# Two-bit bisection with its follow-up work in later attention steps, in-step softmax scaling, and key/query norms inside the projection, in a two-layer decoder kernel on one core

## The diff under test

- Projection: the convolution of the decode tokens and the state transposes move from behind the last weight block to the first blocks behind the q/k/v ones. The squares of q and k, their sums, root, reciprocal, and the spread and multiplication that scale to unit length move from the delta-net block into the later weight blocks. The bias table and its store move behind the first tile's first parts.
- Bisection: each of 16 rounds tries three candidates at once and settles two bits (31 in all). Three predicated copies keep one.
- What was the block behind the attention (marks, ranks, one-hot tiles, 256 small matmuls, the trip of the slots through memory) goes into steps 16 to 28 of the attention, the one-hot tiles in four chunks of 64 columns. Only the trip back, one transpose and two copies stand behind the steps.
- Both attentions: VectorE scales the probabilities of step i at the end of step i.

```diff
-        silu_done = sem0("silu_done")
+        silu_done, g_l2s, g_l2p, g_l2r, g_l2d = (sem0(n) for n in ("silu_done", "g_l2s", "g_l2p", "g_l2r", "g_l2d"))
...
+            squares, norms = oT[:, 6:8], oT[0:40, 5]
+            IN_STATE, IN_TAIL, IN_SQ, IN_ROOT, IN_SPREAD = JAB + 1, JAB + 3, JAB + 5, JAB + 10, JAB + 12
...
-                    act.wait_ge(conv_T, 1)
-                    nc.scalar.activation(dec_in[:, :, :, 0:3],
...
-                    act.wait_ge(conv_T, 2)
...
+                        if n == IN_STATE + 1:
...
+                        if n == IN_TAIL + 1:
+                            act.wait_ge(conv_done, 4 * 12 + 1)
...
+                        if IN_SQ <= n < IN_SQ + 4:
+                            for m in (2 * (n - IN_SQ), 2 * (n - IN_SQ) + 1):
+                                if m >= 2:
+                                    act.wait_ge(g_l2p, m - 1)
+                                nc.scalar.activation(squares[:, m % 2], qkvT[:, m], ACT.Square).then_inc(g_l2s, 1)
+                        if n == IN_ROOT:
+                            act.wait_ge(g_l2p, 8)
+                            nc.scalar.activation(halves(norms), halves(PS[2][0:40, :])[:, :, :HALF], ACT.Sqrt,
+                                                 bias=vec[0:40, EPSC:EPSC + 1]).then_inc(g_l2r, 1)
...
+                        if n == IN_TAIL:
+                            dve.wait_ge(conv_out, 2 * 12 + 1)
...
+                        if n == IN_ROOT + 1:
+                            dve.wait_ge(g_l2r, 1)
+                            nc.vector.reciprocal(norms, norms).then_inc(g_l2r, 1)
+                        if IN_SPREAD < n <= IN_SPREAD + 8:
+                            m = n - IN_SPREAD - 1
+                            dve.wait_ge(g_l2p, 9 + m)
+                            nc.vector.scalar_tensor_tensor(halves(qkvT[:, m]), halves(qkvT[:, m]), 0.125 if m < 4 else 1.0,
+                                                           halves(PS[2 + m % 2][:, :])[:, :, :HALF], ALU.mult, ALU.mult)\
+                                .then_inc(g_l2d, 1)
...
+                        if n == IN_STATE:
...
+                        if n == IN_TAIL:
...
+                        if IN_SQ < n <= IN_SQ + 4:
+                            if n == IN_SQ + 1:
+                                pe.wait_ge(conv_Tout, 2)
+                                pe.wait_ge(const_in, 16 * 6)
+                            for m in (2 * (n - IN_SQ - 1), 2 * (n - IN_SQ - 1) + 1):
+                                pe.wait_ge(g_l2s, m + 1)
+                                at = 38 - (2 * m if m < 4 else 32 + 2 * (m - 4))
+                                for s in range(2):
+                                    mm = nc.tensor.matmul(PS[2][0:40, 512 * s:512 * s + HALF], cst["pick"][:, at:at + 40],
+                                                          squares[:, m % 2, s * HALF:(s + 1) * HALF], start=m == 0, stop=m == 7)
+                                mm.then_inc(g_l2p, 1)
+                        if IN_SPREAD <= n < IN_SPREAD + 8:
+                            m = n - IN_SPREAD
+                            if m == 0:
+                                pe.wait_ge(g_l2r, 2)
+                            if m >= 2:
+                                pe.wait_ge(g_l2d, m - 1)
+                            r = 0 if m < 4 else 32
+                            for s in range(2):
+                                mm = nc.tensor.matmul(PS[2 + m % 2][:, 512 * s:512 * s + HALF], sel_h[r:r + 8, 8 + m % 4, :],
+                                                      norms[r:r + 8, s * HALF:(s + 1) * HALF], start=True, stop=True)
+                            mm.then_inc(g_l2p, 1)
...
-                    pe.wait_ge(b_in, 32)
-                    for s in range(2):
-                        mm = nc.tensor.matmul(PS[3][32:32 + H, 512 * s:512 * s + BAND // 2], rb,
-                                              onehot[:, s * BAND // 2:(s + 1) * BAND // 2], start=True, stop=True,
-                                              tile_position=(64, 32))
-                    mm.then_inc(tk_bias, 1)
-                    for m in range(8):
-                        pe.wait_ge(g_l2s, m + 1)
-                        at = 38 - (2 * m if m < 4 else 32 + 2 * (m - 4))
-                        for s in range(2):
-                            mm = nc.tensor.matmul(PS[2][0:40, 512 * s:512 * s + HALF], cst["pick"][:, at:at + 40],
-                                                  oT[:, m % 2, s * HALF:(s + 1) * HALF], start=m == 0, stop=m == 7)
-                        mm.then_inc(g_l2p, 1)
-                    pe.wait_ge(g_l2r, 2)
-                    for m in range(8):
-                        if m >= 2:
-                            pe.wait_ge(g_l2d, m - 1)
-                        r = 0 if m < 4 else 32
-                        for s in range(2):
-                            mm = nc.tensor.matmul(PS[m % 2][:, 512 * s:512 * s + HALF], sel_h[r:r + 8, 8 + m % 4, :],
-                                                  norms[r:r + 8, s * HALF:(s + 1) * HALF], start=True, stop=True)
-                        mm.then_inc(g_l2p, 1)
                     pe.wait_ge(g_rows, 7)
-                    pe.wait_ge(g_l2d, 8)
                     def prepare(t, part):
                         n, c0 = rows_of(t), P * t
...
-        BITS = 31
...
-        Z, ge = sb("Z", [P, NS, 33], scope=LD), sb("ge", [P, NS, 33], scope=LD)
-        cnt = sb("cnt", [P, NS], BF16, LD)
+        Z, ge = sb("Z", [P, NS, 33], scope=LD), sb("ge", [P, 3, NS, 33], scope=LD)
+        cnt = sb("cnt", [P, 3, NS], BF16, LD)
         onesb = sb("onesb", [P, P], BF16, LD)
-        cur, cand, bit, keep = (sb(n, [P, NS], I32, LD) for n in ("cur", "cand", "bit", "keep"))
+        cur = sb("cur", [P, NS], I32, LD)
+        cand, bits, keep = (sb(n, [P, 3, NS], I32, LD) for n in ("cand", "bits", "keep"))
+        slots = sb("slots", [P, 2, 2, 16], scope=LD)
+        back = sb("back", [32, P], scope=LD)
+        ROUNDS = 16
...
+
...
+            thr, need = piece(NS), piece(NS)
+            rowid = w_flat[:, 3072:3328].rearrange("p (c s) -> p c s", s=4)
+            CH = 64
+            hot_hi = w_flat[:, 0:16 * CH].rearrange("p (c l) -> p c l", l=16)
+            hot_lo = w_flat[:, 16 * CH:48 * CH].rearrange("p (c v l) -> p c v l", v=2, l=16)
...
+            at_slot, at_part, at_strict, at_need, at_back = 512, 576, 640, 704, 736
+            SEL0 = ROUNDS
+            HOT0 = SEL0 + 4
+            SLOTS = HOT0 + 8
...
+                    sp.wait_ge(sr_dve, 4)
...
 
                     def count_keys(i):
                         pe.wait_ge(bs_cnt, i + 1)
-                        nc.tensor.matmul(PS[0][:, 1016:1016 + NS], onesb[:, :], cnt[:, :], start=True, stop=True).then_inc(bs_tot, 1)
+                        n = 3 if i else 1
+                        nc.tensor.matmul(PS[0][:, 1000:1000 + NS * n], onesb[:, :], cnt[:, 0:n].rearrange("p c b -> p (c b)"),
+                                         start=True, stop=True).then_inc(bs_tot, 1)
+
+                    def select(i):
+                        if i == SEL0:
+                            pe.wait_ge(sr_dve, 1)
+                            nc.tensor.matmul(PS[0][:, at_need:at_need + NS], cst["ones"], need, start=True, stop=True).then_inc(sr_pe, 1)
+                        if i in (SEL0, SEL0 + 1):
+                            pe.wait_ge(sr_dve, 2 + i - SEL0)
+                            nc.tensor.matmul(PS[0][:, at_part:at_part + 64], cst["ones"], part, start=True, stop=True)
+                            nc.tensor.matmul(PS[0][:, at_strict:at_strict + 64], cst["strict"], part, start=True, stop=True)\
+                                .then_inc(sr_pe, 1)
+                        q = (i - HOT0) // 2
+                        if HOT0 <= i < HOT0 + 8 and (i - HOT0) % 2:
+                            pe.wait_ge(hot_done, q + 1)
+                            for b in (2 * q, 2 * q + 1):
+                                j, bg = b % 4, b // 4
+                                for c in range(32):
+                                    mm = nc.tensor.matmul(PS[0][32 * j:32 * j + 16, at_slot + 32 * bg:at_slot + 32 * bg + 32],
+                                                          hot_hi[:, 32 * (b % 2) + c],
+                                                          hot_lo[:, 32 * (b % 2) + c].rearrange("p v l -> p (v l)"),
+                                                          start=c == 0 and bg == 0, stop=c == 31, tile_position=(0, 32 * j),
+                                                          skip_group_check=True)
+                            mm.then_inc(sr_pe, 1)
 
                     for h in range(H):
                         c = 512 * (h % 2) + META * (h // 2)
@@ -1586,8 +1667,9 @@
                     for i, (h, t) in enumerate(steps):
                         if i + 1 < NP:
                             logits(i + 1)
-                        if i < BITS:
...
                             count_keys(i + 1)
```

(208 more changed lines are left out.)

147 lines of the change are left out of this document (24 added, 123 removed).

## What the kernel has to compute

```python
def trunk(h, sample):                      # a prompt of 16 + 512 tokens, and 8 decode tokens
    # layer 0: mixer_ab (gated delta net + sparse attention), layer 1: mixer_c (latent attention)
    ...
    hn = rmsnorm(h, norm_mix[li])
    ...
# layer 0, gated delta net: short convolution and silu of q, k, v, then q and k are scaled to unit
# length per head before the chunked recurrence (q also by 64 ** -0.5 = 0.125)
q, k, v, g, beta = gdn_prep(causal_conv(xp, conv_w, t), alpha, braw, a_log, dt_bias)
...
# layer 0, prompt: softmax attention of 8 heads over the 128 keys with the best index score
# layer 0, decode: the 256 best of 4097 keys of each of 8 sequences
sc = index_scores(qi, wi, ki_all)
_, idx = lax.top_k(sc, topk)
k_sel = jnp.where(in_past, gather_rows(cache_k, page_table, past_idx), gather_seq(k_new, new_idx))
...
# layer 1: softmax over all earlier tokens, 8 heads
logits = (q_lat . c + q_pe . kpe) * MLA_SCALE
p = jax.nn.softmax(where(visible, logits, -inf)); o = p . c
...
h = h + sq_relu_mlp(rmsnorm(h, norm_ffn[li]), w_up[li], w_down[li])
```

## Where the time went without the edit

| what | value |
|---|---|
| median of 3 runs (lowest to highest) | 2428.55 us (2424.77 to 2433.51) |
| profiled execution: its own time | 2423.06 us |
| profiled execution: span | 2421.3 us, 36515 instructions |
| TensorE matmul (PE) busy | 2020.5 us, 83% |
| VectorE (DVE) busy | 1112.6 us, 46% |
| ScalarE (ACT) busy | 617.9 us, 26% |
| GpSimd (POOL) busy | 282.4 us, 12% |
| mean granted TensorE clock | 0.869 of full |

### Profiler output for the unedited kernel

How to read it: one execution, slowest core, us unless ns; L and a number is a source line. 1 busy time by engine, 2 the same in 40 slices (tenths; PEclk the granted TensorE clock), 3 DMA queues, 4 the chain that set the end, 5 groups by cost and what they waited for, 6 DMA issues and landing times. The chain is left out here.

```text
span 2421.3 us, 36515 instructions
## 1 busy us (share of the span) xinstructions
PE 2020.5 (83%) x15444; PEld 1739.0 (72%) x15444; DVE 1112.6 (46%) x1806; ACT 617.9 (26%) x1067; POOL 282.4 (12%) x264
## 2 busy tenths in 40 slices
PE   7998689884786663479999999776688889899998
PEld 6998488872544332179999999643455579899998
DVE  6633344535657555455344354433233345353443
ACT  4211311111323220032222122323233333121223
POOL 1000000001440000511011011010122211010011
PEclk9999589996656665589999999887799989999999
DMA  6330420001324000422333333020234532322321
GB/s 185 88 88 4 46 28 1 1 1 37 110 62 110 0 1 1 140 70 83 92 87 87 88 95 79 11 79 0 79 148 166 189 99 79 88 83 76 95 79 36
DMA packets 237369, 175.03 MB, mean 72 GB/s; under 512 B 36461, under 2 KB 222850, under 8 KB 232997
## 3 DMA queue, kind: packets, MB, share of 16 engines
q1 hardware_dynamic: 224900, 117.99, 18.6%
q0 software_dynamic: 11776, 54.54, 6.3%
q10 hardware_dynamic: 544, 0.35, 0.1%
HBM read 163.29 MB, written 9.65 MB: 71 GB/s over the span
## 5 line engine op out<-in xcount | busy, mean ns | idle before, releaser
L280 ACT ACTIVATE w_hi<-raw 128x1024 fp32r<-128x1024 f32 (+1 forms) x192 | 199.2, 1038 | 821.2 <-PE ps L306 821.2
L285 DVE TENSOR_TENSOR w_lo<-raw,w_hi 128x1024 fp32r<-128x1024 f32 (+1 forms) x192 | 274.7, 1431 | 72.4 <-ACT w_hi L280 72.2
L306 PE MATMUL ps<-x_hi,w_hi 128*128 128x268 f32 x1280 | 265.5, 289 | 21.0 <-DVE w_lo L285 21.0
L306 PE MATMUL ps<-x_lo,w_hi 128*128 128x268 f32 x1280 | 263.5, 287 | 0.0
L306 PE MATMUL ps<-x_hi,w_lo 128*128 128x268 f32 x1280 | 263.2, 287 | 0.0
L306 PE MATMUL ps<-xn_hi,w_hi 128*128 128x268 f32 x1168 | 241.9, 288 | 14.6 <-issue 12.0
L306 PE MATMUL ps<-xn_lo,w_hi 128*128 128x268 f32 x1168 | 240.0, 287 | 0.0
L306 PE MATMUL ps<-xn_hi,w_lo 128*128 128x268 f32 x1168 | 239.6, 287 | 0.0
L306 PEld LDWEIGHTS ps<-x_hi,w_hi 128*128 128x128 f32 x1280 | 201.3, 190 | 21.1 <-issue 21.1
L306 PEld LDWEIGHTS ps<-x_lo,w_hi 128*128 128x128 f32 x1280 | 201.8, 190 | 0.0
L306 PEld LDWEIGHTS ps<-x_hi,w_lo 128*128 128x128 f32 x1280 | 200.6, 189 | 0.0
(11 more groups left out here) (567 smaller groups left out, 3227.8 us busy)
## 6 DMA issues: line engine op xcount, KB each, us to landing
raw<-in_w_up SPq DMA_DIRECT2D x64, 512.0 KB, 4.1
raw<-in_w_down SPq DMA_DIRECT2D x64, 512.0 KB, 4.2
raw<-in_w_in_ab SPq DMA_DIRECT2D x32, 512.0 KB, 3.9
raw<-in_w_out_ab SPq DMA_DIRECT2D x8, 512.0 KB, 7.2
raw<-in_w_out_c SPq DMA_DIRECT2D x8, 512.0 KB, 7.2
bias_rows<-oT SPq DMA_DIRECT2D x1, 3136.0 KB
band<-bias_rows SPq DMA_DIRECT2D x8, 320.0 KB
raw<-in_w_in_c SPq DMA_DIRECT2D x5, 512.0 KB, 3.9
```

Of the source, the lines that this page charges most:

```text
L280: nc.scalar.activation(w_hi[:, n % NSPLIT, :nk], raw[:, n % NRAW, :nk], ACT.Copy).then_inc(hi_done, 1)
L285: nc.vector.tensor_tensor(w_lo[:, n % NSPLIT, :nk], raw[:, n % NRAW, :nk], w_hi[:, n % NSPLIT, :nk].bitcast(F32), ALU.subtract).then_inc(s ...
L306: mm = nc.tensor.matmul(PS[n % 2][:, 512 * s:512 * s + HALF], w, x[:, k, s * HALF:(s + 1) * HALF], start=a, stop=b)
```

## Measured

Change in run time: -4.1%.

| | before | after |
|---|---|---|
| median (lowest to highest), us | 2428.58 (2424.77 to 2437.29) | 2330.39 (2322.94 to 2335.56) |
| profiled execution: its own time, span, us | 2423.06, 2421.3 | 2332.15, 2330.2 |
| ratio, 95% interval | | 0.9586 (0.9566 to 0.9607) |
| mean granted clock of the profile | 0.869 | 0.890 |

The account below looks back on a forecast made before the run. No single engine is full where the change acts; chains alternating between engines set the pace. Savings of 20 us (projection), 37 (threshold) and 16 (layer 1) sum to 73 us, predicting 2356 us, range 2335 to 2382.

Parts of the forecast that it names:

- the sign: Whole kernel: faster, given a chance of 0.96, against 0.01 for the same and 0.03 for slower.
- the three places: Projection, threshold and layer 1 attention: chains alternating between engines set the pace; 20, 37 and 16 us saved.
- The norms: Projection: tail behind the weight blocks and unit-length scaling leave the path to the first tile, starting near 261: 20 us saved.
- The layer 1 steps: Layer 1 attention: scaling in the step frees logits from the VectorE-TensorE round trip; 13.4 us a head instead of 15.4: 16 us saved.
- The layer 0 steps and the threshold: Layer 0 attention: the 53 us block almost vanishes, its work enters steps 16 to 28, steps grow 157 to 172: 37 us saved.
- a comparison over three candidates: Threshold rounds: a comparison over 792 elements costs VectorE about 1.0 us against 0.432; a round 3.2 us against 1.75.
- The rival: Layer 0: in-order TensorE waits stretch steps from 4.9 to over 7.5 us, eating all gains, giving 2440 us; slower 0.03.
- sums and spread: Projection: these matmuls of the norms cost TensorE an estimated 14 us together at full clock, plus 2.5 us for transposes.
- little would be given back: Whole kernel: the change holds no transfer that later stages wait for, so little of the 73 us should be lost.

## Review

### Why the prediction was wrong

The forecast had the sign and the three places right and the size wrong: 73 us where 98 were measured, and a range whose low end of 2335 us was above the 2330.4 measured.

**The main cause of the outcome** is that the engines wait less for each other, in two places. In layer 0 the stretch from the first attention step to the decode attention fell from 218.4 to 172.6 us. Moving the ranks and slots of the decode threshold into the attention steps is most of that: with this work run behind the steps again, the stretch is 205.3 us, 32.7 more (the old block was 8.3 us shorter than the new code is there, so against it the move is worth 24.4 us); the rest is the two-bit rounds and the scaling in the step. Scaling the probabilities of a step in that same step saves 30 us in layer 1 (changed alone: 120.2 to 89.8 us, 27 us of the total). The norms in the projection save about 17 us more.

**The layer 1 steps: priced at 16 us, measured 30. This step failed in its size.** With it right, the forecast would have been 2342 us, inside its own range. It said that scaling in the step takes the logits out of the round trip between VectorE and TensorE. That is so. VectorE's waits in the layer 1 steps, before and then after (what waited <- for what: us, times, longest):

```profile
DVE ps L2584 <- PE ps L2445: 78.8, 30, 6.2
```

```profile
DVE ps L2622 <- PE ps L2483: 25.5, 12, 4.2
DVE mstat L2600 <- ACT mpr L2572: 21.5, 31, 0.9
```

In the old order each step waited for logits that stood on TensorE behind the transposes of the scaled probabilities; 78.8 us of such waits fell to 25.5, and 21.5 us of waits for the exponential came in. A step of before: VectorE scales (1664.27), TensorE transposes (1664.99) and only then makes the next logits (1665.85), for which VectorE has waited 2.24 us:

```profile
1664.27 0.50 DVE L2563 TENSOR_SCALAR mpr<-mpr,mstat 128x528 f32<-128x528 f32 x1
1664.99 1.06 PE L2480 MATMUL ps<-consts,mpr 128*128 128x128 f32 x4
1665.85 1.11 PE L2445 MATMUL ps<-kT,qT 128*128 128x272 f32 x2
1667.00 0.30 DVE L2584 TENSOR_TENSOR ps<-ps,consts 128x128 f32<-128x128 f32 x1 [2.24 <-PE ps L2445]
```

In the timeline of after the logits (1600.84, ended by 1602.0) are there before VectorE wants them (1602.91):

```profile
1600.84 1.15 PE L2483 MATMUL ps<-kT,qT 128*128 128x512 f32 x4
1602.57 0.43 DVE L2601 TENSOR_SCALAR mpr<-mpr,mstat 128x400 f32<-128x400 f32 x1
1602.91 0.29 DVE L2622 TENSOR_TENSOR ps<-ps,consts 128x128 f32<-128x128 f32 x1
1603.05 0.28 PE L2515 MATMUL ps<-consts,mpr 128*16 128x128 f32 x1 [1.06 <-DVE mpr L2601]
1603.17 0.49 PE L2518 MATMUL ps<-consts,mpr 128*128 128x128 f32 x3
1603.24 0.71 DVE L2625 TENSOR_REDUCE mstat<-ps 128x1 f32<-128x528 f32 x1
1603.49 0.41 PE L2483 MATMUL ps<-kT,qT 128*128 128x144 f32 x2
```

VectorE goes on to the next step's mask (1602.91) while TensorE only begins to transpose what it has just scaled (1603.05).

What was left out is the clock. All durations were taken from the trace of before, where TensorE had a granted clock of 0.74 in this stretch, a mix of its two levels (1.0 is 2.4 GHz, 0.5 is 1.2 GHz). The faster order leaves TensorE less idle time (23 us of 90 instead of 44 of 120), and the clock went to 0.85. With nothing but three idle products, whose results are never read, ahead of each wait, the old order went from 120.2 to 101.6 us at 0.97; with both, 81.9 us. So four measured points stand: old order 120.2 (0.74) and 101.6 (0.97), new order 89.8 (0.87) and 81.9 (0.98). Order at a nearly full clock is worth 19.7 us, against the 16 that were forecast; the other 10.7 of the 30.4 us came with the clock that the new order brought along (a division that takes the order's worth from the kernels at 0.97 and 0.98; what it is worth at 0.74 wasn't measured). The Trainium skill, TensorE: Matmul & The Clock Gate, section "Why this matters for your kernels", advises against long idle gaps of TensorE between bursts, since its clock drops to the lower level behind them. Here short gaps were enough: in the steps of before no gap of TensorE was longer than 1.7 us, and yet the clock fell several times, as near 1628, in the second of two gaps of 1.47 and 1.67 us (windows of 2 us; the first number behind the comma is the time TensorE was busy, the third from the end the clock):

```profile
1622.00:1624.00 2.00, 1.92 (x8) 0.98 (x6) 0.04 (x1) 0.60 (x1) 0.00 (x0) 1.00 0.00 0
1624.00:1626.00 2.00, 0.61 (x4) 0.53 (x5) 1.26 (x4) 0.76 (x3) 0.00 (x0) 1.00 0.00 0
1626.00:1628.00 2.00, 0.87 (x4) 0.38 (x2) 1.06 (x3) 0.47 (x3) 0.00 (x0) 1.00 0.04 8
1628.00:1630.00 2.00, 1.46 (x6) 1.16 (x6) 0.45 (x2) 1.18 (x4) 0.00 (x0) 0.51 0.00 0
```

**The layer 0 steps and the threshold: priced at 37 us, measured 46.** The steps were to grow from 157 to 172 us and took 162.9. The parts of the sum were right in kind: a comparison over three candidates takes 0.983 us against 0.432 (estimated 1.0), and what stood behind the steps fell from 61.8 to 9.7 us. The steps grew by 6 us where 15 were forecast; this too is a miss of size. Here too the clock rose, from 0.61 to 0.70, but no run separates the clock from the rest in layer 0, so the cause of these 9 us stays open. That scaling in the step would help there is shown, with 9.5 us (172.4 us of steps without it). The rival was that in-order waits on TensorE stretch the steps to over 7.5 us each (by the terms of the forecast itself that gives about 2424 us; the 2440 that it named would take steps of 8 us). Such waits are there. VectorE waited for logits, at the longest where value products stand ahead of them on TensorE, and for the one-hot sums before reusing their tiles and before copying the slots,

```profile
DVE qiT L1871 <- PE ps L1638: 14.3, 7, 3.4
DVE w_flat L1844 <- PE ps L1617: 9.9, 3, 4.9
DVE slots L1855 <- PE ps L1617: 4.8, 1, 4.8
```

29 us in all. Of the 14.3 us of waits for logits 7.0 lie ahead of the first one-hot tile, so only part can come from the new sums. In the old order VectorE sat idle for 60.7 us ahead of the logits' scaling, so it waits less now in spite of them, and a step averaged 5.1 us (162.9 over 32), against 4.9 before.

**The norms: priced at 20 us, first tile 17 us earlier.** The start was forecast near 261 us and came at 264.2. The mis-sized term is the norms' own products: sums and spread were to cost TensorE 14 us at full clock and took 8.0 and 9.3 (the spread alone took 14.0 at a clock of 0.50 before). The two traces alone show only 8.9 us of it left at the first layer 0 step, which looks like a gain given back. It isn't: with the norms' part alone that step starts at 747.5 us, and three kernels without it have 763.9 to 766.0. The trace of before had a delta net 7 to 8 us shorter than the same code has in three others (270.6 against 277.1 to 278.5 us; clock 0.90, against 0.87 in the longest). By the timed runs the norms' part alone is worth 15 us, with an interval from 9 to 22.

**The forecast that little would be given back: true, but 7 us came from where nothing was changed.** From the last output projection to the final transposes before took 455.2 us, after 448.3. The old kernel has two stalls of TensorE there of 6 us each; the profile calls them "issue". The first, in before, and the granted clock around it (windows of 2 us):

```profile
2113.33 0.81 PE L306 MATMUL ps<-xn_hi,w_hi 128*128 128x268 f32 x2 [6.18 <-issue]
```

```profile
2106.00:2108.00 2.00, 1.14 (x10) 0.93 (x8) 0.71 (x1) 0.82 (x1) 0.00 (x0) 1.00 0.58 173
2108.00:2110.00 2.00, 0.00 (x0) 0.00 (x0) 1.22 (x1) 0.24 (x1) 0.00 (x0) 0.83 0.00 0
2110.00:2112.00 2.00, 0.00 (x0) 0.00 (x0) 0.00 (x0) 0.00 (x0) 0.00 (x0) 0.50 0.41 115
2112.00:2114.00 2.00, 0.67 (x3) 0.68 (x4) 0.00 (x0) 0.00 (x0) 0.00 (x0) 0.50 0.54 155
```

TensorE stands still for 6 us at the first product of a weight block and then begins at the lower clock. The stretch took 455.2, 456.0 and 456.5 us in before and the two kernels with only the layer 1 scaling or only the norms changed; 448.3, 448.8 and 450.3 in the three with the new threshold code; 440.0 and 440.0 in the two with idle products. None of the changes touches that stretch, and within each of these three groups the kernels agree to 2 us, so the stretch seems to go by program; but each kernel has one trace. The MLP is a loop in the instruction stream that runs three times and so branches back twice. In the three longest both stalls stand at the first product behind such a branch (2113.33 and 2215.68 us in before) and are 5.5 to 6.2 us long; in the three with the new threshold code TensorE waits 2.7 to 2.8 us at the same two places, for VectorE's part of the weights; in the two with idle products it waits at neither. The MLP of layer 0, the same loop at another place in the program, has no such wait in any kernel. So I take the stall for code that had to be fetched at the loop's back edge; that wasn't tested. The Trainium skill, Runtime: NRT & Kernel Launch, section "Instruction fetch mechanics", says that a taken branch whose target isn't held forces a fetch before execution goes on; that agrees with where the stalls stand, but no run here shows a fetch.

In sum: norms 17, threshold 46, layer 1 30, last MLP 7, together 100 us, where the medians differ by 98 (the two traces differ by 91, as that of before has the short delta net). The forecast missed 14 us in layer 1, 9 in the threshold and the 7 of the MLP, and had 3 too many for the norms.

### What to carry to other kernels

When a change removes waits of TensorE in a stretch where its granted clock lies between its levels, price the products that remain at the clock they will get, not at the one in the old trace: here that was a third of the gain in layer 1. In a loop where two engines hand work to each other, let the engine that closes the step finish it in the same step if the next step's input is already queued ahead of it. Serial glue between blocks is worth moving into a loop even when it makes each step longer: 60 us behind the steps cost 28 us inside them.

### What the runs showed of the hardware that I had not expected

- Three idle 128x128 products in 30 of the 32 steps of layer 1, with results never read, made the steps 18.6 us shorter (120.2 to 101.6 us) by raising the clock from 0.74 to 0.97, and 7.9 us shorter in the new order (89.8 to 81.9 us).
- TensorE's clock fell from its upper to its lower level in a stretch where it was never idle for longer than 1.7 us at a time.
- The same delta-net code took 270.6 us in one execution and 277.1 to 278.5 in three others; a single trace's stretch is good to about 3%, which is as much as some of the gains looked for.
- The last output projection and MLP, the same code in all eight kernels, took 440.0, 448 to 450 or 455 to 457 us; what decides between them is open.
